# Finer counting of weight splits, decay rows by transfer, and new orders in the delta laps

### What does this kernel compute?

```python
xn = rmsnorm_2(x, n_mix_pre)
proj = xn @ w_in
qa, ka, va, za, beta_logit, a_dt, qb, kb, vb, gb, gate_a, gate_b = _split_cols(proj, IN_SIZES)
qkv = jax.nn.silu(causal_depthwise_conv(jnp.concatenate([qa, ka, va], axis=-1), conv_a))
...
g = -jnp.exp(a_log) * jax.nn.softplus(a_dt + dt_bias)
oa = chunk_gated_delta_rule(qa, ka, va, beta, g)
...
g_cum = jnp.cumsum(g, axis=-1)
decay = jnp.exp(jnp.where(causal, g_cum[..., :, None] - g_cum[..., None, :], -jnp.inf))
k_beta = k * beta[..., None]
lower = jnp.where(strict, jnp.einsum('bhncd,bhnmd->bhncm', k_beta, k) * decay, 0.0)
t_inv = lax.linalg.triangular_solve(lower, eye, left_side=True, lower=True, unit_diagonal=True)
```

### What does the change do?

The semaphore `lo_done` goes up by one for each half of a unit, not for each unit, and all waits on it are counted accordingly; the product helpers wait for the first half at step 0 and for the second at step 1. The row of running log decays, made for every head by two matmuls (`row_decay_pe`), is so made for head 0 alone; for the others the sums are transposed once (`turn_rows_pe`), kept in SBUF, and a transfer on ScalarE's queue spreads one row over all partitions a lap ahead. The scaling of x for the norm (`new_x_dve`) goes from the middle of lap 0 to the start of the stage before it. Lap 0 gets its own order on TensorE (`first_lap_levels_pe`), and all laps a new order on VectorE. A buffer that nothing read (`eye`) is gone, and two others share storage with existing ones.

```diff
@@ load_weights, lo, lo_half
-                    Q.wait_ge(lo_done, u - RAW + 1)
+                    Q.wait_ge(lo_done, 2 * (u - RAW + 1))
...
+                V.tensor_tensor(w_lo[:, b, 0:HALF], raw[:, r, 0:HALF], w_hi[:, b, 0:HALF].bitcast(F32),
+                                ALU.subtract).then_inc(lo_done, 1)
...
+        def half_ready(u, step):
+
+            T.wait_ge(lo_done, 2 * u + 1 + step % 2)
@@ features (tokens and square alike)
-            elif (step == 0 and not half) or u == 0:
-                T.wait_ge(lo_done, u + 1)
+            elif (step < 2 and not half) or u == 0:
+                half_ready(u, step)
...
+        def turn_rows_pe():
+            for t in range(NT):
+                mm = T.transpose(bank[7][0:A_HEADS, S + t * P:S + (t + 1) * P], g_cum[:, t, :], ident[:])
+            mm.then_inc(rows_turned, 1)
+
+        def keep_rows_act():
+            A.wait_ge(rows_turned, 1)
+            A.copy(g_rows[:], bank[7][0:A_HEADS, S:2 * S]).then_inc(rows_kept, 1)
+
+        def load_row_act(hd):
+
+            if hd == 1:
+                A.wait_ge(rows_kept, 1)
+            need(A, e_last, hd - 1)
+            A.dma_start(g_row[:, hd % 2, :], g_rows[hd:hd + 1, :].unsqueeze(1).to_broadcast([1, P, S])).then_inc(g_row_in, 16)
+
+        def decay_row(hd):
+            return g_row[:, hd % 2, :] if hd else bank[5][:, 0:S]
...
@@ row_decay_dve
-            V.wait_ge(row_g, hd + 1)
+                V.wait_ge(row_g, 1)
+            else:
+                V.wait_ge(g_row_in, 16 * hd)
...
@@ delta_first_dve
+            new_x_dve()
             gates_dve()
...
+        def first_lap_levels_pe(u):
+
+            head_unit_pe(u, 1, 0, 3)
+            spread_pe(0)
+            head_unit_pe(u, 1, 3, 8)
+            u = unit_d(RAW_V, 2)
+            T.wait_ge(conv_d[0], 2)
+            head_unit_pe(u, 0, 0, 5, tokens)
+            level_a_pe(0, 1)
+            flip_v_pe(0)
+            head_unit_pe(u, 0, 5, 7, tokens)
+            level_b_pe(0, 1)
+            head_unit_pe(u, 0, 7, 8, tokens)
+            u = unit_d(0, 3)
+            head_unit_pe(u, 2, 0, 1, tokens)
+            level_a_pe(0, 2)
+            head_unit_pe(u, 2, 1, 2, tokens)
+            level_b_pe(0, 2)
...
@@ delta_pe
             if first:
-                row_decay_pe(hd)
                 flip_qk_pe(hd)
...
@@ delta_dve, lap 0
+            if hd == 0:
                 older_dve(hd, 1, 1)
                 older_dve(hd, 1, 2)
+                older_dve(hd, 1, 3)
+                low_dve(hd)
+                first_blocks_dve(hd)
+                older_dve(n, 0, 1)
+                older_dve(n, 0, 2)
+                older_dve(n, 0, 3)
+                lo()
+                substitute_dve(hd)
+                key_sides_dve(hd)
+                lo()
+                level_b_dve(hd, 1)
...
@@ delta_dve, laps 4 to 6
+            store_dve(hd - 1)
+            lo_half(0)
             corner_dve(hd)
+            lo_half(1)
...
```

More of the change, by code:

```diff
@@ L285, in lo @@
                 V.wait_ge(hi_done, 2 * u + 1)
-                V.tensor_tensor(w_lo[:, b, 0:HALF], raw[:, r, 0:HALF], w_hi[:, b, 0:HALF].bitcast(F32), ALU.subtract)
+                V.tensor_tensor(w_lo[:, b, 0:HALF], raw[:, r, 0:HALF], w_hi[:, b, 0:HALF].bitcast(F32),
+                                ALU.subtract).then_inc(lo_done, 1)
                 V.wait_ge(hi_done, 2 * u + 2)
@@ L304, in lo_half @@
             V.wait_ge(hi_done, 2 * u + half + 1)
-            ins = V.tensor_tensor(w_lo[:, b, c], raw[:, r, c], w_hi[:, b, c].bitcast(F32), ALU.subtract)
-            if half:
-                ins.then_inc(lo_done, 1)
+            V.tensor_tensor(w_lo[:, b, c], raw[:, r, c], w_hi[:, b, c].bitcast(F32), ALU.subtract).then_inc(lo_done, 1)
             split.lo += half
@@ L321, in first_unit_dve @@
                             w_hi[:, 0, FIRST_PARTS[part]].bitcast(F32),
-                            ALU.subtract).then_inc((first_lo, first_lo, lo_done)[part], 1)
+                            ALU.subtract).then_inc((first_lo, first_lo, lo_done)[part], (1, 1, 2)[part])
         def three(out_ap, l_hi, l_lo, r_hi, r_lo, start, stop, **kw):
@@ L366, in tokens @@
             t, ks = step // 2, quarter(step, half)
-            if step == 0 and not half:
-                T.wait_ge(lo_done, u + 1)
+            if step < 2 and not half:
+                half_ready(u, step)
             for k in ks:
@@ L380, in square @@
             t, k0 = step // 2, 2 * (step % 2)
-            if step == 0:
-                T.wait_ge(lo_done, u + 1)
+            if step < 2:
+                half_ready(u, step)
             for k in range(k0, k0 + 2):
@@ L968, in two_tiles @@
             if (t, n) == CHUNKS[0]:
-                T.wait_ge(lo_done, u + 1)
+                T.wait_ge(lo_done, 2 * (u + 1))
             for k in range(2):
@@ L1011, in wo_pe @@
                 T.wait_ge(out_lo, at.g0 + GROUPS)
-                T.wait_ge(lo_done, u + 4)
+                T.wait_ge(lo_done, 2 * (u + 4))
                 two_tiles(u + 3, 6, banks, *CHUNKS[0], True)
@@ L1154, in down_pe @@
                 T.wait_ge(g_lo, self.l0 + j + 1)
-                T.wait_ge(lo_done, self.down(j) + 1)
+                T.wait_ge(lo_done, 2 * (self.down(j) + 1))
                 for k in range(2):
@@ L1294, in program @@
         gate = sb("gate", [P, 5, NT, A_HEADS], scope=b3)
+        g_rows, g_row = sb("g_rows", [A_HEADS, S], scope=b3), sb("g_row", [P, 2, S], scope=b3)
         sq_junk = sb("d_sq", [P, 512], BF16, scope=scope)
-        ba_hi, ba_lo = (sb(n, [P, KD, 2 * A_HEADS], F32R, scope=scope)[:] for n in ("ba_hi", "ba_lo"))
         zs = sb("d_z", [P, NT, A_DV], scope=scope)
@@ L1303, in program @@
         xt = sb("d_xt", [P, 4, HB], scope=scope)
-        diag, spread = sb("d_diag", [P, NT, BASE], scope=scope), sb("d_spread", [P, NT, BASE, BASE], scope=scope)
+        diag = sb("d_diag", [P, NT, BASE], scope=scope)
         x8 = sb("d_x8", [P, NT, BASE], scope=scope)
@@ L1307, in program @@
         z = sb("d_zm", [P, P], scope=scope)
-        eye = sb("d_eye", [P, HB], scope=scope)
+        spread = z[:].rearrange("p (t i j) -> p t i j", t=NT, i=BASE)
         kb, kdec, qexp, nwt = (sb(n, [P, P], scope=scope) for n in ("d_kb", "d_kdec", "d_qexp", "d_nwt"))
+        ba_hi, ba_lo = (b[:, KD - 1, 0:P].rearrange("p (k n) -> p k n", k=KD) for b in (mid_hi, mid_lo))
         vn = sb("d_vn", [P, NT, A_DV], scope=scope)
@@ L1381, in delta_begin_dve @@
             gates_project_dve()
-            for s, rows in enumerate(HALF_ROWS):
-                V.tensor_copy(eye[rows, :], ident[rows, s * HB:(s + 1) * HB])
             V.tensor_scalar(cap[:], upper[:], 1.0, -NEG, ALU.subtract, ALU.mult)
@@ L1421, in delta_begin_pool @@
             G.wait_ge(delta_in, DELTA_IN)
-        ba_split, ba_mm, gate_copied, gate_mm, beta_exp, gate_abs, soft_exp, soft_log, g_log_done, gsum_mm, gates_done = signals(
-            "ba_split ba_mm gate_copied gate_mm beta_exp gate_abs soft_exp soft_log g_log_done gsum_mm gates_done")
+        ba_split, ba_mm, gate_copied, gate_mm, beta_exp, gate_abs, soft_exp, soft_log, g_log_done, gsum_mm, gates_done, rows_turned, rows_kept, g_row_in = signals(
+            "ba_split ba_mm gate_copied gate_mm beta_exp gate_abs soft_exp soft_log g_log_done gsum_mm gates_done rows_turned rows_kept g_row_in")
         ba_ps = bank[4][:, 0:NT * 2 * A_HEADS].rearrange("p (t n) -> p t n", t=NT)
@@ L1607, in flip_v_pe @@
             need(T, vbeta_done, hd)
-            T.wait_ge(e_last, hd + 1)
+            if hd == 0:
+                T.wait_ge(e_last, 1)
             for t in range(NT):
@@ L1612, in flip_v_pe, with row_decay_pe @@
             mm.then_inc(v_flipped, 1)
[L1614 to L1617, removed]
+        def row_decay_pe():
+            T.wait_ge(gates_done, 1)
             for t in range(NT):
-                mm = T.matmul(bank[5][:, t * P:(t + 1) * P], g_log[:, t, hd:hd + 1].to_broadcast([P, P]), upper[:],
+                mm = T.matmul(bank[5][:, t * P:(t + 1) * P], g_log[:, t, 0:1].to_broadcast([P, P]), upper[:],
                               start=True, stop=True)
@@ L1625, in row_decay_dve @@
                 V.wait_ge(gates_done, 1)
-            V.wait_ge(row_g, hd + 1)
+                V.wait_ge(row_g, 1)
+            else:
+                V.wait_ge(g_row_in, 16 * hd)
             need(V, e_last, hd)
+            row_g_hd = decay_row(hd)
             for t in range(NT):
-                V.tensor_scalar(lo_dec[:, t, :], bank[5][:, t * P:(t + 1) * P], g_cum[:, t, hd:hd + 1], 0.0, ALU.subtract, ALU.max)
+                V.tensor_scalar(lo_dec[:, t, :], row_g_hd[:, t * P:(t + 1) * P], g_cum[:, t, hd:hd + 1], 0.0, ALU.subtract, ALU.max)
             for t in range(NT):
-                V.scalar_tensor_tensor(up_dec[:, t, :], bank[5][:, t * P:(t + 1) * P], g_cum[:, t, hd:hd + 1], cap[:], ALU.subtract, ALU.min)
```

(78 more changed lines are left out.)

### Where does the old version spend its time?

The page is one execution under the profiler, slowest core; times in us unless marked ns, Lnnn a source line. Parts: engine busy times, 40 slices in busy tenths (PEclk is TensorE's granted clock), DMA queues, the critical chain, the costliest instruction groups (busy, mean ns, idle before and its releaser), DMA issues.

```text
span 1319.7 us, 23183 instructions
## 1 busy us (share of the span) xinstructions
PE 1302.3 (99%) x9430; PEld 1176.5 (89%) x9430; DVE 932.4 (71%) x1600; ACT 716.5 (54%) x1256; POOL 85.4 (6%) x181
## 2 busy tenths in 40 slices
PE   9999999999999999999999999999999999999998
PEld 8988999999879999989899988878999888989896
DVE  7866887777887977777877788855666645765553
ACT  7555665556566655567555566654334443744442
POOL 1000000000000000000122233200000000000000
PEclk9999999999999999999999999999999999999999
DMA  8443465553334555544333323355544455465540
GB/s 331 157 160 129 161 222 192 192 191 129 136 135 149 221 191 192 192 151 157 125 128 123 116 102 110 107 213 213 192 173 154 164 191 175 150 250 190 178 144 33
DMA packets 34027, 218.34 MB, mean 165 GB/s; under 512 B 4096, under 2 KB 6656, under 8 KB 8448
## 3 DMA queue, kind: packets, MB, share of 16 engines
q1 hardware_dynamic: 30608, 211.83, 44.4%
q10 hardware_dynamic: 3312, 5.02, 1.3%
HBM read 215.78 MB, written 1.05 MB: 164 GB/s over the span
## 4 chain that ended last, share of the span: by engine, by line
PE 90%; DVE 5%; issue 1%; ACT 1%; POOL 1%; DMA 1%; SPq 0%; DVEq 0%; ACTq 0%; POOLq 0%
PE bank L327 28%; PE bank L329 27%; PE bank L328 27%; DVE sb_w_lo L305 1%; DVE sb_wide L1532 1%; PE bank L715 1%; PE bank L766 1%; PE bank L1728 1%; PE bank L1745 1%; DMA sb_raw<-stream 1%; PE bank L441 1%; PE bank L787 1%; DVE sb_d_x L1695 1%; DVE sb_w_lo L286 0%; POOL sb_small L1578 0%
## 5 line engine op out<-in xcount | busy, mean ns | idle before, releaser
L327 PE MATMUL bank<-sb_h_hi,sb_w_hi 128*128 128x256 f32 x1504 | 430.4, 286 | 4.1 <-DVE sb_w_lo L288 3.3
L328 PE MATMUL bank<-sb_h_lo,sb_w_hi 128*128 128x256 f32 x1504 | 419.7, 279 | 0.0
L329 PE MATMUL bank<-sb_h_hi,sb_w_lo 128*128 128x256 f32 x1504 | 419.6, 279 | 0.0
L286 DVE TENSOR_TENSOR sb_w_lo<-sb_raw,sb_w_hi 128x1024 fp32r<-128x1024 f32 x184 | 224.5, 1220 | 105.9 <-ACT sb_w_hi L278 105.7
L327 PEld LDWEIGHTS bank<-sb_h_hi,sb_w_hi 128*128 128x128 f32 x1504 | 282.4, 188 | 10.2 <-issue 7.2
L328 PEld LDWEIGHTS bank<-sb_h_lo,sb_w_hi 128*128 128x128 f32 x1504 | 282.0, 188 | 2.8 <-issue 1.4
L329 PEld LDWEIGHTS bank<-sb_h_hi,sb_w_lo 128*128 128x128 f32 x1504 | 282.4, 188 | 0.0
L278 ACT CAST sb_w_hi<-sb_raw 128x1024 fp32r<-128x1024 f32 x188 | 197.1, 1048 | 100.1 <-PE bank L329 98.2
L288 DVE TENSOR_TENSOR sb_w_lo<-sb_raw,sb_w_hi 128x1024 fp32r<-128x1024 f32 x184 | 224.1, 1218 | 0.0
L279 ACT CAST sb_w_hi<-sb_raw 128x1024 fp32r<-128x1024 f32 x188 | 197.7, 1051 | 0.0
L327 PE MATMUL bank<-sb_w_hi,sb_h_hi 128*128 128x256 f32 (+1 forms) x512 | 161.7, 316 | 5.1 <-DVE sb_w_lo L305 3.1
(11 more groups left out here) (372 smaller groups left out, 1929.2 us busy)
## 6 DMA issues: line engine op xcount, KB each, us to landing
sb_raw<-stream SPq DMA_DIRECT2D x199, 1024.0 KB, 4.8
sb_row<-rows ACTq DMA_DIRECT2D x3, 512.0 KB, 4.5
sb_x<-x SPq DMA_DIRECT2D x4, 256.0 KB, 4.7
sb_raw<-stream SPq DMA_DIRECT2D x2, 512.0 KB, 6.0
sb_norm_b<-norm_b ACTq DMA_DIRECT2D x4, 256.0 KB, 4.5
out<-sb_x SPq DMA_DIRECT2D x4, 256.0 KB, 2.0
sb_retain<-retain ACTq DMA_DIRECT2D x1, 768.0 KB, 4.2
sb_masks<-mask_full ACTq DMA_DIRECT2D x1, 192.0 KB, 7.0
```

Of the source, the lines that this page charges most:

```text
L286: V.tensor_tensor(w_lo[:, b, 0:HALF], raw[:, r, 0:HALF], w_hi[:, b, 0:HALF].bitcast(F32), ALU.subtract)
L327: T.matmul(out_ap, l_hi, r_hi, start=start, stop=False, **kw)
L328: T.matmul(out_ap, l_hi, r_lo, start=False, stop=False, **kw)
L329: return T.matmul(out_ap, l_lo, r_hi, start=False, stop=stop, **kw)
```

### How fast was the old version?

| | before |
|---|---|
| median of 3 runs | 1321.75 us (1320.88 to 1322.78) |
| the profiled execution | 1321.06 us |
| its span | 1319.7 us |
| TensorE matmul busy (PE) | 1302.3 us, 99% |
| VectorE busy (DVE) | 932.4 us, 71% |
| ScalarE busy (ACT) | 716.5 us, 54% |
| GpSimd busy (POOL) | 85.4 us, 6% |
| chain that ended last, by engine | PE 90%, DVE 5% |

### What was expected?

TensorE, busy for 99% of the span, was taken to bound the kernel. Terms 3.9 - 0.2 + 3.7 + 1.5 + 2.5 = 11.4 us, less about 0.6 us, gave 1321.75 - 10.8 = 1310.9 us, range 1307.5 to 1315.0.

### What happened to the run time?

The edit saved 1.2% of the run time.

The changed kernel takes 1306.35 us (median of four runs, 1305.88 to 1306.44) beside 1322.16 us for the kernel before on the same chip: ratio 0.988, 95% interval 0.9864 to 0.9896. It is 15.8 us faster.

A forecast was written before the change was run, and what follows sets the result against it.

The forecast's parts named there:

- The waits at the ends of laps 4 to 6: TensorE's waits of about 1.6 us each at the next unit's start; some 0.4 us of each stays, 3.7 us won.
- The price of a wait: TensorE's waits in the delta laps, counted as 4.9 + 3.1 us for low parts, 0.8 us taps, 0.6 us spread diagonal.
- laps 1 to 3: TensorE's waits for low parts there, about 0.5 us each, ended by the half count: 1.5 us won.
- The matmuls of the decay rows: Seven heads lose the row's 0.55 us on TensorE, 3.9 us won; two replacing transposes cost about 0.2 us once.
- The removed matmuls as a term that adds to the others: Decay rows taken off TensorE, 3.9 us less 0.2 us, summed with the gains from ended waits to 11.4 us.
- Lap 0: 3.0 us of TensorE waits there; moving the scaling of x brings low parts and taps earlier: 2.5 us won.
- The feared new waits at half a step between the groups of a level: In lap 0's new order ScalarE must copy within half a step between two matmul groups: 0.5 us of new waits.
- Outside the laps: Rest of the kernel beyond the delta laps: no gain expected, as TensorE hardly waits there.
- The deduction of 0.6 us for new waits that were not seen: About 0.6 us taken off the 11.4 us sum for new waits at no named place.
- The way to slower: New orders put VectorE's inverse chain on the path: about 2.5 us wait in seven laps, about 1328 us; slower 0.04.

### Why the prediction missed its range

The main cause of the measured outcome is that TensorE's waits for VectorE in the laps of the delta rule ended: 9.4 us of them were printed between 586 and 870 us before, 0.5 us after. Two parts of the change do this together. With the waits for low parts put back to whole units, the changed kernel took 1312.01 us, 5.7 us more than its 1306.35 us; with VectorE's old order put back in laps 4 to 6 it took 1311.07 us, 4.7 us more. Each of the two brings back waits at the ends of laps 4 to 6, so these prices overlap and do not add up. The removed matmuls of the decay rows are the smaller part: with them put back it took 1308.80 us, 2.5 us more.

The prediction forecast a faster kernel by this mechanism, a sum of 11.4 us and 10.8 us after a deduction. The gain was 15.8 us, and the time, 1306.35 us, lies 1.2 us below the range of 1307.5 to 1315.0 us. The direction was right, and the parts were the right ones; the terms for the waits were too small, and the one for the removed matmuls was too large.

- **The waits at the ends of laps 4 to 6: forecast 3.7 us won, with 0.4 us of each left; this step failed.** By start distances 1.86 us went at such an end (2.23 to 0.37 us) and nothing stayed, about 5.6 us for the three. The prediction reckoned with the half count, one subtraction of 1.2 us, but not with the new order of VectorE in these laps. It moves the query sides and V's scaling into 2.00 us of idle time, so that the first half is ready before TensorE arrives. The 0.4 us are also not what the prediction's own words give for the old order: 1.6 us less 1.2 us, and 0.55 us more because TensorE arrives sooner, is 0.95 us. With the old order put back in these laps 0.98 us of wait stood there; with the half count alone on the kernel before, where the row matmuls still delay TensorE, it was 0.49 us.
- **The price of a wait: read from the printed idle time, and so too small.** A printed 1.62 us cost 1.86 us and a printed 0.54 us cost 0.70 us, because the printed time begins at a matmul's modelled end. For laps 1 to 3 the forecast was 1.5 us and the trace gives 3 x 0.70 = 2.1 us, which the half count alone on the kernel before won as well (102.01 to 99.91 us).
- **The matmuls of the decay rows: forecast 3.9 us less 0.2 us; this was too large.** With them put back the changed kernel was 2.5 us slower. Laps 1 to 4 hold the 0.5 us each that was forecast, but laps 5 and 6 only 0.3 us: in lap 5 the small matmuls that use the state start 6.59 us after the flips in the changed kernel and 6.36 us with the row matmuls back, with no wait printed in either, and no run shows why. The replacement also cost lap 0 more than its transposes: ScalarE's copy of the rows and its issue of the first transfer delay VectorE's taps by 0.94 us, and TensorE waits 0.5 us.
- **The removed matmuls as a term that adds to the others: it does so only where no wait follows.** With the transfers alone, on the kernel before, laps 0 to 3 were 2.40 us shorter. At the ends of laps 4 to 6 the time went into the wait, which grew from 1.62 to 2.11 us, and behind two of these waits the granted clock then stood at 0.51 and 0.50 for about 3.2 us. That kernel took 1321.27 us against 1321.31 us.
- **Lap 0: forecast 2.5 us for its waits; it won 3.50 us, of which about 0.5 us is head 1's removed row.** The scaling of x in the gap ahead of the gates is about 1.3 us of it: with it back in lap 0 the lap took 29.78 us instead of 28.48 us. The feared new waits at half a step between the groups of a level did not come; the one new wait has another cause, the rows' work on ScalarE.
- **Outside the laps: nothing was forecast.** About 0.5 us was won at the second weight unit of the program, whose printed wait of 0.31 us is gone: its first matmul starts 0.12 us after the matmul before it instead of 0.58 us. It is 0.12 us in the half count alone too. With whole units put back it is only 0.17 us, as TensorE came later there by a wait in the first unit, so that run does not settle this place.
- **The deduction of 0.6 us for new waits that were not seen** was about right in size: 0.5 us in lap 0 is new, though at a place that the prediction did not have.
- **The way to slower**, a VectorE chain that holds TensorE up in every lap, did not happen in the changed kernel; the transfers alone came closest to it.

What stays open: lap 0's new order on TensorE was not tried apart from its order on VectorE and ScalarE, so the rest of lap 0's gain is not divided between them. VectorE's new order in laps 1 to 3 was not tried apart either, but it shows no share: there the half count alone won 2.10 us and the transfers alone 1.89 us, together 3.99 us, and the changed kernel 3.91 us.

### What carries over to other kernels?

A matmul that is taken away ahead of a wait can win nothing until the wait is ended, as the transfers alone showed at the ends of laps 4 to 6; look at what follows it, not at its own time. Price a wait of TensorE by the distance between the starts around it, less the normal distance, since the printed idle time is too small where matmuls overlap. Where another engine is late at a hand-over, look for its idle time earlier in the same lap, and move work into it that does not depend on what it waits for; then hand over in halves.

### What did the runs show of the hardware?

**A wait of TensorE can be followed by a stretch at the lower clock.** In the profile of the kernel before, TensorE stood 1.62 us at the end of lap 4 and the granted clock was 1.00 afterwards. The same stretch just after the wait, before:

```profile
789.30:792.50 3.20, 3.20 (x28) 3.15 (x27) 3.20 (x9) 2.25 (x7) 2.89 (x6) 1.00 0.85 284
```

With the rows by transfers alone it stood 2.11 us, and from 786.6 to 789.8 us the granted clock was 0.51, the lower of the two levels (1.2 of 2.4 GHz), and 128x256 matmuls started 0.21 us apart instead of 0.12 us. It happened after two of three such waits: from 844.8 to 880 us, with the third wait of 2.1 us, the clock was 1.00. The Trainium skill, in TensorE: Matmul & The Clock Gate, Part 1, says that the throttled state is the default and activity releases it; the rows agree in that 0.51 stands right behind the wait and 0.95 in the next stretch, in which TensorE is busy throughout.

The length of the wait alone does not decide it. Of 21 further executions of the kernel before, nine had a mean granted clock of 0.998. The 25 executions of the changed kernel and of the five kernels that count by halves or keep the new order, whose longest printed wait in the laps is 1.2 us, had 0.999 or 1.000. Where the kernel before loses clock is not shown, as only an execution at 1.000 was profiled.

**VectorE reads the row faster from SBUF than from PSUM.** The start of lap 1 on VectorE, before and then after:

```profile
656.28 0.61 DVE L1629 TENSOR_SCALAR sb_d_lo_dec<-bank,sb_gate 128x128 f32<-128x128 f32 x2 [0.36 <-PE bank L1619]
656.81 0.60 DVE L1631 SCALAR_TENSOR_TENSOR sb_d_up_dec<-bank,sb_gate,sb_cap 128x128 f32<-128x128 f32 x2
```

```profile
651.89 0.47 DVE L1655 TENSOR_SCALAR sb_d_lo_dec<-sb_g_row,sb_gate 128x128 f32<-128x128 f32 x2
652.28 0.60 DVE L1657 SCALAR_TENSOR_TENSOR sb_d_up_dec<-sb_g_row,sb_gate,sb_cap 128x128 f32<-128x128 f32 x2
```

The two subtractions take 0.53 us from start to next start with the row in PSUM and 0.39 us with it in SBUF, 0.07 us less each; for head 0, whose row stays in PSUM, they take 0.53 us in the changed kernel too. The Trainium skill, in Perfetto Trace Analysis, section Optimizing Scalar/DVE Operations, gives an access overhead of about 60 ns on SBUF and 125 ns on PSUM; these rows agree, while the operation with a second tensor (L1631, L1657) takes 0.60 us in both.
